# A Pool wait behind the convolution in the projections, and a third gate buffer with reordered splits in the joint mix stage

## What was changed

In the projections Pool waits, before it splits the weights of tile m, also until VectorE has finished all convolutions of tiles up to m - 2. In the joint mix stage z and xs get a third buffer, in two slots of acc that no longer hold needed data (they later hold the residual tiles 0 and 1, whose load moves behind the last gate loads). VectorE makes the low parts of token tiles 0 to 2 one pass later, behind the gating of tile 2 to 4. The weight tile 0 is split in pass 0, tile 1 in pass 4, and then two tiles a pass in passes 5 to 7; ScalarE's half of it moves behind the roots and the high parts.

```diff
@@ projections, gpsimd @@
                     if m >= 2:
                         pool.wait_ge(chunk_done[2], m)
+                        pool.wait_ge(convolved, count(convs, m - 1))
                     nc.gpsimd.tensor_copy(rounded(w_high[:, :, :]), w[:, :, :]).then_inc(high_taken, 1)
@@ mix_out @@
+        z = [z[:, 0, :], z[:, 1, :], acc[:, 0, :]]
+        xs = [xs[:, 0, :], xs[:, 1, :], acc[:, 1, 0:GW]]
...
+        split_at = lambda t: [m for m in range(KT) if m == t == 0 or 1 <= m and t == FIRST + m // 2]
@@ mix_out, sync @@
                 def gates(t):
-                    if t >= 2:
-                        sp.wait_ge(scaled, t - 1)
-                    sp.dma_start(z[:, t % 2, :]..., S.z_dram[:, :, t * P:(t + 1) * P]).then_inc(loaded[t % 2], 16)
+                    if t >= 3:
+                        sp.wait_ge(scaled, t - 2)
+                    sp.dma_start(z[t % 3]..., S.z_dram[:, :, t * P:(t + 1) * P]).then_inc(loaded[t % 3], 16)
...
                 def residual(m):
                     if m >= 2:
                         sp.wait_ge(inverted, m - 1)
+                    else:
+                        sp.wait_ge(scaled, NX - 2)
...
-                for t in range(2):
+                for t in range(3):
                     gates(t)
                 for m in range(2):
                     weights(m)
+                for t in range(3, NX):
+                    gates(t)
+                    for m in split_at(t):
+                        if m >= 2:
+                            weights(m)
+                    if t > FIRST:
+                        residual(t - FIRST + 1)
                 for m in range(2):
                     residual(m)
-                for t in range(2, NX):
-                    weights(t)
-                    gates(t)
-                    if t >= 4:
-                        residual(t - 2)
-                for m in range(NX - 2, KT):
+                sp.wait_ge(inverted, NX)
+                for m in range(NX - FIRST + 1, KT):
                     residual(m)
-                sp.wait_ge(inverted, NX)
@@ mix_out, scalar @@
                     squares(t)
-                    weight_high(t)
                     roots(t)
                     if t >= 1:
                         high(t - 1)
+                    for m in split_at(t):
+                        weight_high(m)
@@ mix_out, vector @@
                 for t in range(NX):
                     gated(t)
+                    if 2 <= t <= FIRST:
+                        low(t - 2)
                     inverse(t)
-                    if t >= 1:
+                    if t >= FIRST:
                         low(t - 1)
-                    weight_low(t)
-                    if t >= NX - 2:
-                        add(t - NX + 2)
+                    for m in split_at(t):
+                        weight_low(m)
+                    if t > FIRST + 1:
+                        add(t - FIRST - 2)
                 low(NX - 1)
-                for i in range(2, KT + 2):
+                for i in range(NX - FIRST - 2, KT + 2):
                     add(i)
```

More of the change, by code:

```diff
@@ L1445, in mix_out @@
     FIRST = SEQ // (2 * P)
-    with ExitStack() as ctx, stage(nc, "in0", "in1", "w_in0", "w_in1", "w_high_done", "w_split", "x_weighted", "y_gated", "o_gated", "summed",
+    with ExitStack() as ctx, stage(nc, "in0", "in1", "in2", "w_in0", "w_in1", "w_high_done", "w_split", "x_weighted", "y_gated", "o_gated", "summed",
                                    "rooted", "inverted", "scaled", "transposed", "high_done", "low_done", "tile_done", "added",
@@ L1450, in mix_out @@
                                    *[f"x_out{m}" for m in range(KT)]) as (
-            in0, in1, w_in0, w_in1, w_high_done, w_split, x_weighted, y_gated, o_gated, summed, rooted, inverted, scaled, transposed, high_done,
+            in0, in1, in2, w_in0, w_in1, w_high_done, w_split, x_weighted, y_gated, o_gated, summed, rooted, inverted, scaled, transposed, high_done,
             low_done, tile_done, added, squared, collected, token_sums, mean_done, n_rooted, n_inverted, spread, t_done, h_high,
@@ L1454, in mix_out @@
         x_in, x_out = moved[:KT], moved[KT:]
-        loaded, w_in = [in0, in1], [w_in0, w_in1]
+        loaded, w_in = [in0, in1, in2], [w_in0, w_in1]
         tile = lambda n, shape: ctx.enter_context(nc.sbuf_tensor(n, shape, F32))
@@ L1479, in gates @@
                 def gates(t):
-                    if t >= 2:
-                        sp.wait_ge(scaled, t - 1)
-                    sp.dma_start(z[:, t % 2, :].rearrange("p (n c) -> p n c", c=P), S.z_dram[:, :, t * P:(t + 1) * P]).then_inc(loaded[t % 2], 16)
-                    sp.dma_start(xs[:, t % 2, :].rearrange("p (n c) -> p n c", c=P),
-                                 S.tok_dram[:, 2 * GH:3 * GH, (NC + t) * P:(NC + t + 1) * P]).then_inc(loaded[t % 2], 16)
+                    if t >= 3:
+                        sp.wait_ge(scaled, t - 2)
+                    sp.dma_start(z[t % 3].rearrange("p (n c) -> p n c", c=P), S.z_dram[:, :, t * P:(t + 1) * P]).then_inc(loaded[t % 3], 16)
+                    sp.dma_start(xs[t % 3].rearrange("p (n c) -> p n c", c=P),
+                                 S.tok_dram[:, 2 * GH:3 * GH, (NC + t) * P:(NC + t + 1) * P]).then_inc(loaded[t % 3], 16)
                 def weights(m):
@@ L1525, in weighted @@
                 def weighted(t):
-                    pool.wait_ge(loaded[t % 2], 32 * (t // 2 + 1))
-                    mul(h64(xs[:, t % 2, :]), h64(xs[:, t % 2, :]), over(S.row[:, d0:d0 + 8], [P, 8, SP])).then_inc(x_weighted, 1)
+                    pool.wait_ge(loaded[t % 3], 32 * (t // 3 + 1))
+                    mul(h64(xs[t % 3]), h64(xs[t % 3]), over(S.row[:, d0:d0 + 8], [P, 8, SP])).then_inc(x_weighted, 1)
                 weighted(0)
@@ L1536, in _ @@
                         pool.wait_ge(transposed, t - 1)
-                    mul(y_rows[t % 2][:, :], xs[:, t % 2, :], ss[:, t % 2, 4:5].to_broadcast([P, GW])).then_inc(scaled, 1)
+                    mul(y_rows[t % 2][:, :], xs[t % 3], ss[:, t % 2, 4:5].to_broadcast([P, GW])).then_inc(scaled, 1)
                 for c in range(2):
@@ L1612, in squares @@
                     act.wait_ge(y_gated, t + 1)
-                    nc.scalar.activation(z[:, t % 2, GW:2 * GW], xs[:, t % 2, :], ACT.Square, accum_out=ss[:, t % 2, 4:5]).then_inc(summed, 1)
+                    nc.scalar.activation(z[t % 3][:, GW:2 * GW], xs[t % 3], ACT.Square, accum_out=ss[:, t % 2, 4:5]).then_inc(summed, 1)
                 def roots(t):
@@ L1678, in gated @@
                     dve.wait_ge(x_weighted, t + 1)
-                    link(tt(xs[:, t % 2, :], xs[:, t % 2, :], y, ALU.add))
-                    tt(xs[:, t % 2, :], xs[:, t % 2, :], z[:, t % 2, GW:2 * GW], ALU.mult).then_inc(y_gated, 1)
+                    link(tt(xs[t % 3], xs[t % 3], y, ALU.add))
+                    tt(xs[t % 3], xs[t % 3], z[t % 3][:, GW:2 * GW], ALU.mult).then_inc(y_gated, 1)
                     if t >= 2:
                         dve.wait_ge(transposed, t - 1)
-                    tt(out[:, t % 2, :], o, z[:, t % 2, 0:GW], ALU.mult).then_inc(o_gated, 1)
+                    tt(out[:, t % 2, :], o, z[t % 3][:, 0:GW], ALU.mult).then_inc(o_gated, 1)
                 def inverse(t):
```

## What the kernel has to compute

```python
def token_mixers(h, w_in, ...):
    proj = h @ w_in
    q, k, v, z_g, a_g, b_g, z_s, x_s, B_s, C_s, dt_s = _split(proj, GDN_SPLITS + SSM_SPLITS)
    qkv = jax.nn.silu(dwconv1d(jnp.concatenate([q, k, v], axis=-1), gdn_conv_w))
    q = l2norm(q.reshape(Bsz, L, GDN_HEADS, GDN_DK)) * (GDN_DK ** -0.5)
    k = l2norm(k.reshape(Bsz, L, GDN_HEADS, GDN_DK))
    ...
    o = o_f + _flip(o_b)
    o = rmsnorm(o, gdn_norm_g) * jax.nn.silu(z_g.reshape(...))
    y = y_f + _flip(y_b) + ssm_D[:, None] * xs
    y = rmsnorm(y.reshape(Bsz, L, SSM_W) * jax.nn.silu(z_s), ssm_norm_g)
    return jnp.concatenate([o, y], axis=-1)

# in the block
mix_x, _ = token_mixers(hx, *mixer_params, ctx_states, True)
x = x + g1 * (mix_x @ w_out[l])
x = x + g2 * conv_glu(modulate(rmsnorm(x, norm2_g[l]), sh2, sc2), *ffn_params, True)
```

## Where the time went without the edit

| | before |
|---|---|
| median of 3 executions | 3973.45 us (3966.54 to 3977.34) |
| profiled execution, its own time | 3966.97 us |
| span of the profile | 3965.2 us |
| TensorE (PE) busy in the span | 3566.4 us (90%) |
| granted TensorE clock, 100-200 / 200-300 / 300-400 us | 0.90 / 0.86 / 0.90 |
| granted clock, 500-600 us (projections without unit tiles) | 1.00 |
| PE busy, 1090-1127 us (joint mix before its products) | 7.87 of 37 us, clock 0.50 |
| PE busy, 1127-1166 us (first products) | 33.53 of 39 us, clock 0.89 |

### One profiled run, no edit

One profiled execution on the slowest core, in us unless ns is written; L12 is line 12 of the kernel. 1 busy time (PEld: TensorE's weight loads), 2 busy tenths in 40 slices (PEclk: granted clock), 3 DMA queues, 4 the chain that ended last, 5 costly groups with the idle time before them and its releaser, 6 DMA issues. The chain is left out here.

```text
span 3965.2 us, 50489 instructions
## 1 busy us (share of the span) xinstructions
PE 3566.4 (90%) x21530; PEld 2682.7 (68%) x21530; DVE 1660.0 (42%) x2317; ACT 879.2 (22%) x1535; POOL 1158.8 (29%) x775
## 2 busy tenths in 40 slices
PE   5989996999768999999978999989999995899995
PEld 3777885888656888878866777778778872333331
DVE  4333455667554877752242333420652324111112
ACT  3222323223142011110222333310530121111110
POOL 3111215767432444433520000033333321222220
PEclk7888998999978999999977988999999997999997
DMA  5123336454241111121210000011211236999996
GB/s 232 64 91 110 116 132 171 119 140 104 61 140 43 48 50 49 51 85 48 70 38 16 11 11 6 1 54 44 58 43 48 91 135 268 367 374 372 380 383 267
DMA packets 324775, 484.92 MB, mean 122 GB/s; under 512 B 27288, under 2 KB 276016, under 8 KB 307144
## 3 DMA queue, kind: packets, MB, share of 16 engines
q1 hardware_dynamic: 302776, 445.98, 32.4%
q0 software_dynamic: 18432, 23.12, 1.6%
q10 hardware_dynamic: 3344, 12.58, 0.8%
HBM read 533.57 MB, written 75.96 MB: 154 GB/s over the span
## 5 line engine op out<-in xcount | busy, mean ns | idle before, releaser
L1835 PE MATMUL ps_ff<-ffn_in_high,ff_parts 128*128 128x512 f32 x1408 | 435.9, 391 | 12.1 <-PEq L98 12.1
L2400 POOL CAST w_br_high<-acc 128x1024 fp32r<-128x1024 f32 x56 | 71.5, 1277 | 937.0 <-DMA acc<-in_w_in_dram 527.2
L1835 PEld LDWEIGHTS ps_ff<-ffn_in_high,ff_parts 128*128 128x128 f32 x1408 | 265.7, 189 | 67.7 <-issue 12.3
L1835 PE MATMUL ps_ff<-ffn_in_low,ff_parts 128*128 128x512 f32 x704 | 275.0, 391 | 0.0
L1937 DVE SCALAR_TENSOR_TENSOR acc<-grid,vec,acc 128x1024 f32<-128x1024 f32 x154 | 254.1, 1650 | 5.5
L2770 PE MATMUL mo_ps_h<-mo_w,mo_xT 128*64 128x512 f32 x1024 | 228.4, 599 | 2.3 <-DVE mo_xT L2979 2.3
L2984 DVE TENSOR_TENSOR mo_g<-mo_s,mo_ps_h 128x256 f32<-128x256 f32 x48 | 20.2, 421 | 499.5 <-ACT mo_s L2846 499.5
L1835 PE MATMUL ps_ff<-hidden_high,ff_parts 128*128 128x512 f32 x704 | 219.4, 392 | 7.3 <-DVE hidden_low L1924 7.3
L2435 PE MATMUL ps_br<-u_high,w_br_high 128*128 128x512 f32 x512 | 203.4, 397 | 10.8 <-POOL w_br_low L2402 10.1
L1821 POOL CAST ff_parts<-acc 128x1024 fp32r<-128x1024 f32 (+1 forms) x66 | 83.6, 1267 | 440.7 <-PE ps_ff L1835 419.8
L2435 PE MATMUL ps_br<-u_low,w_br_high 128*128 128x512 f32 x512 | 200.0, 391 | 0.0
(11 more groups left out here) (616 smaller groups left out, 8055.7 us busy)
## 6 DMA issues: line engine op xcount, KB each, us to landing
mo_w<-in_exp_w_dram SPq DMA_DIRECT2D x64, 2048.0 KB, 15.3
mo_w<-in_exp_w_dram SPq DMA_DIRECT2D x64, 1024.0 KB, 10.3
tokp<-tok_scratch SPq DMA_DIRECT2D x20, 896.0 KB, 11.7
pj_w_mod<-in_w_ada_columns_dram SPq DMA_DIRECT2D x32, 512.0 KB, 4.9
acc<-in_w_in_dram SPq DMA_DIRECT2D x32, 512.0 KB, 4.0
feat<-feat_scratch SPq DMA_DIRECT2D x20, 768.0 KB, 9.9
DT<-rows_scratch SPq DMA_DIRECT2D x20, 768.0 KB, 8.8
acc<-in_ffn_w_gate_dram SPq DMA_DIRECT2D x22, 512.0 KB, 4.3
```

The costliest lines, as they stand in the source:

```text
L1835: last = mm(ps[t % sets][:, c, 0:width], rounded(a[:, k, :]), rounded(x[:, k, at:at + width]), start=(k == 0 and j == 0), stop=(k == n - 1 ...
L2400: nc.gpsimd.tensor_copy(rounded(high[:, :, :]), raw[t % 2][:, :, :]).then_inc(high_taken, 1)
```

## Measured

The kernel now needs 1.0% less time.

The changed kernel took 3930.75 us (3927.96 to 3933.53, three executions) against 3973.45 us (3966.54 to 3977.34): a ratio of 0.9895 with a 95% interval from 0.987 to 0.992, so 42.7 us faster by medians. The first fence is the head of the page of the changed kernel.

The account below looks back on a forecast made before the run. TensorE was taken to set the pace in projections and joint mix stage, losing time to other engines' order. Savings of 16 + 8 + 8 = 32 us gave 3942 us, between 3922 and 3960.

Parts of the forecast that it names:

- Convolution stretched by Pool, 16 us of waiting taken away: Projections: VectorE's second convolution step takes 3.56 us beside Pool's split, 1.55 alone; eight TensorE waits lose 2.0 us each.
- Clock given back, 8 us: Projections: after shorter gaps TensorE's 20 small products, 4.00 us at half clock, speed up by about 1 us a tile.
- Pool's split still in time: Projections: Pool's split, put behind the convolution, still ends long before its weights are wanted a tile later.
- Mix stage, first product 13 us sooner, 5 us given back, 8 us left: Joint mix stage: third buffer cuts the 10 us cycle to 6; first product 13 us sooner, about 8 us remain.
- Why 5 us were given back: Joint mix stage: transposes of tiles 6 and 7 wait, loads behind weight loads, VectorE waiting for residual tile 0; 5 us.

## Review

### Why the prediction was right

The prediction was 3942 us, between 3922 and 3960, and faster with a chance of 0.88. The kernel took 3930.75 us. The main cause of the gain is that in the projections Pool no longer splits weights while VectorE convolves: with that one wait alone the kernel took 3939.36 us against 3966.02, a ratio of 0.9942 (0.9925 to 0.9958), and TensorE's waits for the squares fell from 34.1 to 16.9 us. The mix stage's part alone gave 3958.17 us, a ratio of 0.9984 (0.9973 to 0.9994).

- **Convolution stretched by Pool, 16 us of waiting taken away: right.** The second convolution step had a median of 3.57 us in the 20 tiles and has 1.55 with Pool behind it; the first step went from 1.02 to 0.89. TensorE's waits for the squares fell from 34.1 to 16.9 us, by 17.2. In the trace before, Pool's low-part split ran from 392.70 to 395.55, the convolution step began at 393.33 and ended at 396.89: it ended 1.34 us after Pool did, as if it had stood still till then and done nearly all its 1.55 us afterwards. The Trainium skill, "SBUF — State Buffer", section "Who interferes with whom", says that a VectorE instruction with two inputs in SBUF contends with a GpSimd instruction that reads SBUF, that their shared ports are an exclusive lock, and that issue order decides which one blocks. The trace agrees nearly: a full standstill would have put the end 1.55 us behind Pool's, and it came 1.34 us behind.
- **Clock given back, 8 us: the mechanism was right, its size varies.** In the changed kernel's trace the stage shrank by 24.1 us, of which 17.2 are the waits, so about 7 us came from faster products. With the Pool wait alone it was 32.2 us, so 15. Over six traces of kernels with the wait the projections took 478.4 to 490.0 us, against 511.0 and 509.6 without it. The spread is the clock: from 110 to 415 us all six have the same 288.1 us of busy TensorE, and the granted clock there is 0.94 where the projections took 478.4 and 478.8 us, then 0.93, 0.92 and 0.91, and 0.90 where they took 490.0; without the wait it is 0.88. (One trace each, but the order holds in all of them.) Before, the 8 gaps were 4.3 us on average (34.1 / 8) and the small products behind each took 4.0 to 4.4 us. With gaps of about 2.2 us they took from 2.39 to 4.43 us. At full clock they take 2.39 us; the prediction's estimate of 2.0 was a little low. The Trainium skill, "TensorE: Matmul & The Clock Gate", section "What's actually happening", tells of two clock levels and says that the number of slow matmuls at a kernel's start varies from run to run. The traces agree on the levels (small products at 1.00 and, for most of their time, at half); that the slow part varies between executions of one code is seen here behind gaps inside the kernel, not at its start.
- **Pool's split still in time: right.** Split later, it ended at 381.66 us in one such tile, 8.9 us before Pool's next split began at 390.52, and the profile shows no wait of TensorE for weights in the projections.
- **Mix stage, first product 13 us sooner, 5 us given back, 8 us left: right in size, the cause named in part.** The cycle of a token tile went from 10 us to 5.63 (6 forecast), the first product came 15.6 us sooner in the stage (53.7 to 38.1), and 4.7 us were given back behind it (121.6 to 126.3). So 10.9 us stayed in that trace, 8.8 with the mix changes alone, and 11.6 in a second trace of the whole change. The prediction put the shorter cycle down to the third buffer. That is only part of the cause: the third buffer alone brought the first product 1.5 us sooner, the new order of low parts and splits alone 8.2, both together 15.6.
- **Why 5 us were given back: right but for tile 7.** The loads for tiles 6 and 7 stood in the queue behind weight loads that wait for a split, and the first residual tile came late. Pool waited for the rows of both tiles, 10.9 and 12.7 us, but TensorE only for tile 6 (7.2 us against 1.3 for tile 7). With those loads issued ahead of the weights the stage took 156.9 us instead of 164.4, and VectorE's wait of 7.4 us for the residual and TensorE's of 7.2 us for tile 6 were gone; a second trace of the whole change took 163.7. The timed ratio of 0.9904 (0.9887 to 0.9922) can't be told from that of the whole change.
- **What the prediction did not ask: whether the buffer needs the new order.** It does. From first gate load to first product the stage took 53.7 us before, 45.5 with the new order alone, 52.2 with the third buffer alone, and 38.1 with both. With two buffers the cycle was 8.4 us, with about 5 us a tile of waiting for the rows; with three buffers and the old order it was 8.8 us, set by the round through ScalarE's and VectorE's work with a weight split in each pass.

The terms came to 32 us and 42.7 were measured. The two profiled executions, in which the stages can be read, lie 33.5 us apart, with 35.0 us won in the two changed stages, so the forecast sum is close to what the change itself does there. The kernel before had a median of 3973.45 us in the first comparison and of 3966.02 and 3964.54 in two later ones with 13 and 11 executions; against the last, the same changed kernel is 31.3 us faster (ratio 0.9905, 0.9886 to 0.9924). The two parts measured alone give 0.9942 and 0.9984, together about 0.9926. So most of the 10.7 us beyond the sum can be the scatter of three executions; no run shows another cause, and whether the two parts help each other by a few us stays open.

The recurrences, whose code is the same in all kernels, took 4.8 us less in the changed kernel's trace. Over eight traces they ranged from 454.2 to 461.7 us, in two groups: 454.2 to 456.0 us in the four with both the third buffer and the new order, 458.1 to 461.7 in the four without one or both. One trace of each kernel does not show whether that is chance, and no cause was found.

### What to carry to other kernels

When VectorE's steps of one shape differ twofold in time, look at what Pool does beside the long one; if the long one is on the way to TensorE and Pool has slack, put Pool behind it with one wait. A gap of TensorE can cost more than its length, since the products behind it may run at half clock. Before adding a buffer, ask whether the work between loads fits in the shorter cycle, and whether the queue holds its loads behind others that wait: here the buffer alone was worth 3.1 us of the stage, the new order alone 0.8, and both together 10.9 (one trace each, and traces of the same mix stage differ by up to 2.8 us).

### What the runs showed of the hardware

Blocking between Pool and VectorE goes both ways. Pool's cast takes 1.04 us alone, but 1.87 us when a two-input product of VectorE began just before it (VectorE at 377.12 for 1.22 us, Pool at 377.36), and VectorE's product then kept its 1.22 us. In the shortened mix cycle this contention is what is left: VectorE's two-input steps of 0.69 us take 1.41 and 1.52 us in passes 2 to 4, beside Pool's work.

TensorE's clock fell from 2.4 to 1.2 GHz once in each of the eight tiles with squares, in all eight traces (read in slices of half a microsecond): in the gap, among the 20 products of one column behind it, or right behind those, also after gaps of 2.2 us and also where the small products took 2.39 us at full clock. With the shorter gaps the stretches at the lower level were shorter on the whole (granted clock from 110 to 415 us 0.90 to 0.94 against 0.88), but none was missing. How long they are varies between executions of the same projections. Here are the same 305 us, first with the Pool wait alone (projections 478.8 us), then in a second trace of the whole change (490.0 us):

```profile
110.00:415.00 305.00, 288.11 (x1503) 248.10 (x1502) 119.71 (x132) 88.32 (x131) 62.90 (x34) 0.94 0.31 107
```

```profile
110.00:415.00 305.00, 288.10 (x1447) 248.55 (x1446) 114.38 (x124) 85.01 (x126) 59.90 (x33) 0.90 0.29 100
```

TensorE is busy equally long in both and gets through 1503 products in one and 1447 in the other. A difference of a few us in such a stage between two single traces is therefore no evidence.
